# A hybrid decoder block on eight cores: who multiplies the modulation weights, in what order loads and copies run, where the output projection begins, and how decay sums are formed

**Profile.** The page is one execution under the profiler, slowest core; times in us unless marked ns, Lnnn a source line. Parts: engine busy times, 40 slices in busy tenths (PEclk is TensorE's granted clock), DMA queues, the critical chain, the costliest instruction groups (busy, mean ns, idle before and its releaser), DMA issues.

```text
span 517.8 us, 8269 instructions; the slowest of 8 cores (515.3 to 517.8 us)
## 1 busy us (share of the span) xinstructions
PE 455.5 (88%) x3108; PEld 404.4 (78%) x3108; DVE 349.4 (67%) x599; ACT 272.1 (53%) x524; POOL 137.6 (27%) x75
## 2 busy tenths in 40 slices
PE   6599189899699899999678959899999999999993
PEld 4367168898588677876468848899999999999992
DVE  2766466754788988888653872676667667698533
ACT  1714474971575576574514554465666566544420
POOL 1044503000000000000210630355545554463432
PEclk9799589999799899999779989899999999999997
DMA  8974393361464566563840730455565566669902
GB/s 214 341 273 159 125 274 136 112 204 41 135 232 157 204 250 211 199 241 122 283 166 0 235 91 2 157 154 178 186 192 185 172 184 189 193 206 295 311 7 81
DMA packets 26215, 91.86 MB, mean 177 GB/s; under 512 B 3136, under 2 KB 4416, under 8 KB 26048
## 3 DMA queue, kind: packets, MB, share of 16 engines
q1 hardware_dynamic: 26176, 91.35, 54.5%
HBM read 90.29 MB, written 1.05 MB: 176 GB/s over the span
## 4 chain that ended last, share of the span: by engine, by line
PE 56%; DVE 24%; ACT 9%; issue 5%; DMA 3%; SPq 1%; POOL 1%; DVEq 0%; ACTq 0%; POOLq 0%
PE ps L497 35%; PE ps L754 9%; DVE stage L1104 6%; PE ps L481 3%; DMA KEPT_X<-xc 3%; DVE ring L1117 2%; DVE ring L1133 2%; PE ps L515 2%; PE ps L628 1%; DVE pFI L1280 1%; DVE WP L1125 1%; ACT ring L811 1%; PE ps L736 1%; ACT ring L788 1%; DVE SM L1315 1%
## 5 line engine op out<-in xcount | busy, mean ns | idle before, releaser
L406 POOL TENSOR_TENSOR ring<-stage,ring 128x1024 fp32r<-128x1024 f32 x36 | 104.0, 2889 | 303.0 <-ACT ring L788 302.6
L497 PE MATMUL ps<-H,ring 128*128 128x258 f32 (+2 forms) x1296 | 165.3, 290 | 7.7 <-DVE H L1450 4.1
L497 PEld LDWEIGHTS ps<-H,ring 128*128 128x128 f32 x1296 | 163.0, 192 | 9.6 <-issue 8.8
L481 PE MATMUL ps<-WP,ring 128*128 128x512 f32 x408 | 100.8, 404 | 3.2 <-DVE WP L1125 3.2
L788 ACT ACTIVATE ring<-stage 128x1024 fp32r<-128x1024 f32 x84 | 85.7, 1050 | 31.1 <-DMA stage<-wu 12.8
L481 PEld LDWEIGHTS ps<-WP,ring 128*128 128x128 f32 x408 | 77.7, 194 | 21.7 <-issue 5.0
L1117 DVE TENSOR_TENSOR ring<-stage,ring 128x1024 fp32r<-128x1024 f32 x48 | 64.5, 1344 | 19.8 <-ACT ring L788 15.7
L754 PE MATMUL ps<-HID,ring 128*128 128x256 f32 x528 | 64.2, 283 | 0.9 <-DVE HID L1478 0.5
L754 PEld LDWEIGHTS ps<-HID,ring 128*128 128x128 f32 x528 | 63.6, 192 | 1.5 <-DVE HID L1478 0.7
L1104 DVE SCALAR_TENSOR_TENSOR stage<-stage,CT 128x1024 f32<-128x1024 f32 x32 | 44.7, 1397 | 3.6 <-DMA stage<-wada 1.6
L1058 ACT ACTIVATE cv<-ps,PARS 128x256 f32<-128x256 f32 x44 | 24.2, 557 | 33.8 <-PE ps L497 33.8
(11 more groups left out here) (234 smaller groups left out, 580.5 us busy)
## 6 DMA issues: line engine op xcount, KB each, us to landing
stage<-wu SPq DMA_DIRECT2D x86, 512.0 KB, 4.8
stage<-wada SPq DMA_DIRECT2D x48, 512.0 KB, 5.0
stage<-xc SPq DMA_DIRECT2D x13, 512.0 KB, 4.7
stage<-xt SPq DMA_DIRECT2D x13, 512.0 KB, 4.8
W<-wfi SPq DMA_DIRECT2D x4, 512.0 KB, 16.4
KEPT_X<-xc SPq DMA_DIRECT2D x3, 512.0 KB, 10.5
XR<-xr SPq DMA_DIRECT2D x1, 1032.0 KB, 10.1
out<-M SPq DMA_DIRECT2D x4, 256.0 KB, 2.4
```

The lines of the kernel that those rows point to most:

```text
L406: pool.tensor_tensor(lo, raw(it), hi.bitcast(fp32), ALU.subtract).then_inc(s["lo_p"], 1)
L481: ins = mm(ps[:, bank(it), :], x[:, a, k, :], WP[:, z, k, :], start=(k == 0 and not a and not z), stop=(k == KD - 1 and z == 1))
L497: ins = mm(ps[:, bank(it), 0:n], w[:, a, k, :], rhs(z, k), start=(k == 0 and not a and not z), stop=(k == KD - 1 and z == 1))
```

**Starting point.**

| what | value |
|---|---|
| median of 3 runs | 521.35 us (520.88 to 553.82) |
| the profiled execution | 520.32 us, span 517.8 us on the slowest core |
| busy share of the span | TensorE 88%, VectorE 67%, ScalarE 53%, GpSimd 27% |
| 40 to 60 us | TensorE busy 12.46 us, VectorE 9.74, granted clock 0.84, DMA share 0.52 |
| 200 to 220 us (loop) | TensorE busy 19.86 us, VectorE 16.97, granted clock 1.00 |
| 240 to 260 us (end of the loop) | TensorE busy 14.37 us, VectorE 14.69, granted clock 0.83 |
| 100 to 120 us (before the loop) | TensorE busy 20.00 us, VectorE 11.30 |

**Task.**

```python
mod = silu(c) @ w_ada + b_ada                       # 6 x 1024
sh1, sc1, gt1, sh2, sc2, gt2 = split(mod, 6)
h = rms_norm(x, g_pre_mix) * (1 + sc1) + sh1        # x: 2048 x 1024, fp32
hq, hf, hi, hgate, pv, aq, ak, av = split(h @ w_in)
o_a = hgrn2(hq, hf, hi, hgate)    # gated linear recurrence, chunks of 64, 4 heads of 64:
                                  # state = exp(sum log f) * state + k^T v over all earlier tokens
o_b = pool_mixer(pv)              # causal average pools
o_c = sink_swa_attention(aq, ak, av)                # window 128, 8 heads of 64
mix = concat(o_a, o_b, o_c) @ w_out
x = x + gt1 * rms_norm(mix, g_post_mix)
h = rms_norm(x, g_pre_ffn) * (1 + sc2) + sh2
u = causal_conv3(h @ w_up) + conv_b;  g, v = split(u)
x = x + gt2 * rms_norm((gelu(g) * v) @ w_down, g_post_ffn)
```

**Patch.** Shift blocks 1 and 3, which GpSimd multiplied and ScalarE summed, go to VectorE like the other six. The four kept pieces of x are loaded ahead of the first part of `wfi` and of `ada` 10 and 11; ScalarE makes the third scaled part of `WP` before it waits for the statistics, and the high half of weight block 0 before the first H. Four later modulation blocks are summed ahead of the loop, so that its slots hold 20 instead of 24, and the take, softplus and logs of past tile 0 move ahead of it too. The logs of the decays are split into two fp32r halves (a copy on ScalarE, a subtraction on VectorE), and each triangular matmul is two fp32r passes where it was one in fp32. Three output units begin with their four attention blocks before the recurrence's last matmuls (`o_mm`). Buffers are placed anew so that this fits.

```diff
-SHIFT_ON_POOL = (1, 3)
-ADA_SLOTS = (1, 1, 1, 1, 2, 2, 2, 2, 2, 2, 2, 2, 2, 2)
+ADA_EARLY = 4
+ADA_SLOTS = (1, 1, 1, 1, 1, 2, 2, 2, 1, 2, 2, 1, 2, 1)
-ORDER = [("ada", 8), ("ada", 9), ("f", 0), ("m", 0), ("m", 1), ("ada", 10), ("ada", 11), ("m", 2), ("m", 3), ("f", 1),
+ORDER = [("ada", 8), ("ada", 9), ("m", 0), ("m", 1), ("f", 0), ("m", 2), ("m", 3), ("ada", 10), ("ada", 11), ("f", 1),
...
-ORDER += [("w", 2), ("w", 3), ("c", 0)] + [("w", u) for u in range(4, U_OUT)] + [("x", KEPT), ("x", KEPT + 1)]
+ORDER += [("w", 2), ("w", 3), ("c", 0)] + [("w", u) for u in range(4, U_OUT)] + [("ada", i) for i in ADA_LATER[:2]] + [("x", KEPT)]
+ORDER += [("ada", i) for i in ADA_LATER[2:ADA_EARLY]] + [("x", KEPT + 1)]
...
# GpSimd
-            pool.wait_ge(s["ct_ready"], 1)
-            modulated(SHIFT_ON_POOL[0])
             low(0)
-            modulated(SHIFT_ON_POOL[1])
             low(1)
...
# TensorE
                 if i:
                     pe.wait_ge(s["pba"], i)
-                    mm(ps[:, 4, 0:256], TRI[:, 1, :], pL[:, (i - 1) % 3, :], start=False, stop=True, skip_group_check=True)
+                    for z in range(2):
+                        mm(ps[:, 4, 0:256], TRI[:, 1, :], pL[:, (i - 1) % 3, z, :], start=False, stop=True, skip_group_check=True)
...
+            pe.wait_ge(s["att_ready"], 2 * NC)
+            for o in range(PV_BANK + 1):
+                unit(U_OUT + o, mixed, EXT, ks=range(4))
             pe.wait_ge(s["intra_mm"], 1)
...
             for o in range(EARLY):
-                unit(U_OUT + o, mixed, EXT, ks=range(KD - 2))
+                unit(U_OUT + o, mixed, EXT, ks=range(4 if o <= PV_BANK else 0, KD - 2))
...
# ScalarE
             high_kept(0)
+            high_kept(1)
             fi_high(0)
-            for p in range(1, KEPT):
-                high_kept(p)
+            high_kept(2)
+            high_kept(3)
             fi_high(1)
+            fi_high(2)
             act.wait_ge(s["stat_mm"], 1)
             inv_rms(ps[:, 5, 0:KWIN], KWIN, D, RB[:], "rb_ready")
-            fi_high(2)
             fi_high(3)
...
-            summed(0)
-            h_high(0)
             high(0)
-            summed(1)
-            h_high(1)
             act.wait_ge(s["xn_ready"], KEPT)
             high(1)
+            h_high(0)
+            h_high(1)
...
+            def past_log_high(i):
+                act.wait_ge(s["plog_32"], i + 1)
+                act.activation(pL[:, i % 3, 0, :], pX[:], ACT.Copy).then_inc(s["plog_hi"], 1)
...
# VectorE
                 for i in ADA_SHIFT[two]:
-                    if i in SHIFT_ON_POOL:
-                        dve.wait_ge(s["mod_a"], SHIFT_ON_POOL.index(i) + 1)
-                    else:
-                        modulation(i, in_psum)
+                    modulation(i, in_psum)
...
+            def past_log_low(i):
+                dve.wait_ge(s["plog_hi"], i + 1)
+                tt(pL[:, i % 3, 1, :], pX[:], pL[:, i % 3, 0, :].bitcast(fp32), ALU.subtract).then_inc(s["plog"], 1)
...
                 for a in ada_of_slot(i):
                     modulation(a)
+                if 1 <= i < PAST:
+                    past_log_low(i)
```

More of the change, by code:

```diff
@@ L70 @@
 ADA_LATER, ADA_LAST = list(range(2 * KD, 5 * KD)), list(range(5 * KD, 6 * KD))
-SHIFT_ON_POOL = (1, 3)
-ADA_SLOTS = (1, 1, 1, 1, 2, 2, 2, 2, 2, 2, 2, 2, 2, 2)
-assert sum(ADA_SLOTS) == len(ADA_LATER)
+ADA_EARLY = 4
+ADA_SLOTS = (1, 1, 1, 1, 1, 2, 2, 2, 1, 2, 2, 1, 2, 1)
+assert ADA_EARLY + sum(ADA_SLOTS) == len(ADA_LATER)
 GATE_AFTER = {u: ADA_LAST[(u - U_DOWN - 4) // 2] if (u - U_DOWN - 4) // 2 < KD else None for u in range(U_DOWN + 4, UNITS)}
-ada_of_slot = lambda i: ADA_LATER[sum(ADA_SLOTS[:i]):sum(ADA_SLOTS[:i + 1])] if i < len(ADA_SLOTS) else []
-ORDER = [("ada", 8), ("ada", 9), ("f", 0), ("m", 0), ("m", 1), ("ada", 10), ("ada", 11), ("m", 2), ("m", 3), ("f", 1),
+ada_of_slot = lambda i: ADA_LATER[ADA_EARLY + sum(ADA_SLOTS[:i]):ADA_EARLY + sum(ADA_SLOTS[:i + 1])]
+ORDER = [("ada", 8), ("ada", 9), ("m", 0), ("m", 1), ("f", 0), ("m", 2), ("m", 3), ("ada", 10), ("ada", 11), ("f", 1),
          ("ada", 12), ("ada", 13), ("f", 2), ("ada", 14), ("ada", 15), ("f", 3), ("ada", 0), ("ada", 1), ("w", 0),
          ("ada", 2), ("ada", 3), ("w", 1), ("ada", 4), ("ada", 5), ("ada", 6), ("ada", 7)]
-ORDER += [("w", 2), ("w", 3), ("c", 0)] + [("w", u) for u in range(4, U_OUT)] + [("x", KEPT), ("x", KEPT + 1)]
+ORDER += [("w", 2), ("w", 3), ("c", 0)] + [("w", u) for u in range(4, U_OUT)] + [("ada", i) for i in ADA_LATER[:2]] + [("x", KEPT)]
+ORDER += [("ada", i) for i in ADA_LATER[2:ADA_EARLY]] + [("x", KEPT + 1)]
 for _i in range(PAST):
@@ L178, in hymba_core @@
         early0 = sb("early0", [P, 2, KD, P], f32r, early_at)
+        early1 = sb("early1", [P, 2, KD, P], f32r, early_at)
         early_at.close()
[L180 to L183, removed]
+        early_at = ExitStack()
+        sb("early0_place", [P, 2 * KD * P], fp32, early_at)
+        LAST_X = sb("LAST_X", [P, D], fp32, early_at)
+        early_at.close()
+        early_at = ExitStack()
+        pFI = sb("pFI", [P, 3, 512], fp32, early_at)
+        pT = sb("pT", [P, 256], fp32, early_at)
+        pX = sb("pX", [P, 256], fp32, early_at)
+        pL = sb("pL", [P, 3, 2, 256], f32r, early_at)
+        TRI = sb("TRI", [P, 2, P], f32r, early_at)
+        early_at.close()
+        sb("early_place", [P, 4 * KD * P])
         tmp_at = ExitStack()
@@ L263, in hymba_core @@
         VA = sb("VA", [P, 4, P])
[L264 to L267, removed]
         ps = ctx.enter_context(nc.psum_tensor("ps", [P, 8, 512], fp32))
@@ L272, in hymba_core @@
         names += [f"fi_loaded{i}" for i in range(4)] + [f"kept{i}" for i in range(KEPT)]
-        names += """c_exp c_rep c_mm ct_ready mod_done mod_p mod_a ab_ready sh_ready sh_rep consts zr_zero aq_zero fi_hi fi_lo bias_mm bias_ready hi_x hi_w lo_x lo_y lo_v lo_p split_done
+        names += """c_exp c_rep c_mm ct_ready mod_done ab_ready sh_ready sh_rep consts zr_zero aq_zero fi_hi fi_lo bias_mm bias_ready hi_x hi_w lo_x lo_y lo_v lo_p split_done
           sq_done r_done act_steps dve_steps pool_steps sq_x stat_mm rb_ready r_mm xn_ready h_hi h_ready
@@ L277, in hymba_core @@
           av_evac v_tr v_ready k_copied aq_evac s_mm s_max probs p_norm p_tr pt_ready pv_mm att_hi att_ready
-          pfi psp plog tri pb_mm pba pkd past_mm intra_mm o_mm o_sq o_gated on_mm on_r mix_ready g_evac g_exp
+          pfi psp plog plog_32 plog_hi tri pb_mm pba pkd past_mm intra_mm o_mm o_sq o_gated on_mm on_r mix_ready g_evac g_exp
           pv_evac pool_ready pool_mm pool_t32 m_sq m_added m_stat m_r x1_ready x1_sq x1_stat x1_r h2_xn h2_hi h2_ready
@@ L408, in low @@
                 pool.sem_inc(*freed(it))
[L410 to L413, removed]
             pool.wait_ge(s["rb_ready"], 1)
@@ L436, in _ @@
             pool.wait_ge(s["con_loaded"], 16 * 5)
+            pool.wait_ge(s["split_done"], SPLIT["w", 1] + 1)
             step(pool.tensor_tensor(TRI[:, 0, :], ccol("newer"), ccol("ident"), ALU.add))
-            pool.tensor_tensor(TRI[:, 1, :], ones[:], TRI[:, 0, :], ALU.subtract).then_inc(s["tri"], 1)
+            pool.tensor_tensor(TRI[:, 1, :], ones[:], TRI[:, 0, :].bitcast(fp32), ALU.subtract).then_inc(s["tri"], 1)
             for u in range(U_OUT, U_UP):
@@ L593, in past_decay @@
                     pe.wait_ge(s["pba"], i)
-                    mm(ps[:, 4, 0:256], TRI[:, 1, :], pL[:, (i - 1) % 3, :], start=False, stop=True, skip_group_check=True)
+                    for z in range(2):
+                        mm(ps[:, 4, 0:256], TRI[:, 1, :], pL[:, (i - 1) % 3, z, :], start=False, stop=True, skip_group_check=True)
                 pe.wait_ge(s["plog"], i + 1)
-                mm(ps[:, 4, 0:256], TRI[:, 0, :], pL[:, i % 3, :], start=(i == 0), stop=True, skip_group_check=True)\
-                    .then_inc(s["pb_mm"], 1)
+                for z in range(2):
+                    ins = mm(ps[:, 4, 0:256], TRI[:, 0, :], pL[:, i % 3, z, :], start=(i == 0 and not z), stop=True, skip_group_check=True)
+                ins.then_inc(s["pb_mm"], 1)
             def past_state(i):
@@ L625, in _ @@
             pe.wait_ge(s["sh_rep"], 1)
-            pe.wait_ge(s["mod_done"], 2 * KD - len(SHIFT_ON_POOL))
+            pe.wait_ge(s["mod_done"], 2 * KD)
             for k in range(KD):
@@ L699, in _, with mixed @@
             mm(ps[:, 6, 0:EXT], PW[:, 1, :], PV[:, 1, ext], start=True, stop=True).then_inc(s["pool_mm"], 1)
+            def mixed(z, k):
+                k = MIX_ORDER[k]
+                return MIXB[:, z, k, :] if k < 4 else MIXA[:, z, k - 4, :]
+            pe.wait_ge(s["att_ready"], 2 * NC)
+            for o in range(PV_BANK + 1):
+                unit(U_OUT + o, mixed, EXT, ks=range(4))
             pe.wait_ge(s["intra_mm"], 1)
@@ L707, in _ @@
             ins.then_inc(s["o_mm"], 1)
-            def mixed(z, k):
-                k = MIX_ORDER[k]
-                return MIXB[:, z, k, :] if k < 4 else MIXA[:, z, k - 4, :]
```

(55 more changed lines are left out.)

**Estimate beforehand.** VectorE's chain was taken to bound the start, VectorE the loop with TensorE close behind, and waits for the state its end. 521.35 - 11 - 1.5 - 3 = 505.9, put at 507 us for waits appearing elsewhere, range 501 to 512.5.

**Effect.** The kernel now needs 3.0% less time.

The changed kernel took 505.37 us (504.07 to 507.10 in four runs) against 521.56 us for the kernel before in the same session: ratio 0.9696, interval 0.9653 to 0.9738. The prediction said 507 us, range 501 to 512.5.

What follows compares the result with a forecast made beforehand.

Steps and rivals of the forecast that it cites:

- The start was forecast at 11 us: Start of the kernel, bound by a chain through VectorE: 11 us come off, between 7 and 15.
- the two shift products on VectorE would remove a wait of 8.59 us: Start: VectorE's 8.59 us wait for shift blocks 1 and 3 goes, for two products of about 1.3 us.
- half should go: Start: half goes of VectorE's 3.70 us wait for the third scaled part and slow operations of 5.09 and 2.31 us.
- The loop was forecast at 1.5 us: Loop: fewer products and tile 0's work leaving, against new subtractions and shorter triangular passes, take 1.5 us off.
- VectorE sets the pace: Loop: VectorE is the limit, with TensorE close behind, busy 19.86 of 20 us.
- Tile 0's work was put at 2 us: Loop, first slot: moving tile 0's work out saves some 2 us.
- Four products were put at 1.23 us: Loop slots: four products of 1.23 us each leave VectorE's work.
- the new subtractions were charged at their full 0.42 us in 13 slots: Loop: splitting the logs adds 13 VectorE subtractions of about 0.42 us.
- mostly beside the limit: Loop: TensorE's triangular passes, 0.43 us from one to the next, may halve, mostly without setting the pace.
- The output was forecast at 3 us: Loop's end: 36 attention matmuls, about 4.4 us, run while TensorE waits for the state; 3 us come off.
- 2 forecast: Loop's end: the attention matmuls placed ahead delay the twenty state matmuls by about 2 us.
- The stated way to the other side: Start and loop: loads and the added subtraction in a VectorE-bound loop give back the start's gain, ending at 522 us.

**Why the time came out near the forecast, and which terms did not.**

The kernel went from 521.56 to 505.37 us, and 507 us was forecast. The main cause is that VectorE's chain, which set the pace both in the start and in the loop, lost work and waits at its tightest places. Two parts carry most of it. With the four later modulation products and the work of the first tile of other tokens (tile 0) put back into the loop the kernel took 514.2 us, 8.8 more than with the whole change. With the two shift products put back on GpSimd and ScalarE it took 511.2 us, 5.8 more. The early start of the output projection is worth 1.7 us (507.1 without it), the new order of loads and copies about 1 us (506.4), which is not clear of the scatter. The split of the decay logs costs: without it the kernel took 499.0 us, 6.4 less.

Taken one by one these add up to 10.9 us and not to 16.2. Stage by stage, in means of the eight cores, they come close. The bias was done 8.6 us earlier; the shift products make 6.6 of it and the order 1.4. The loop was 4.9 us shorter; the work taken out of it makes 7.9 less 3.4 for the split. From the last take (VectorE's first operation on a finished tile) to the mix it was 4.2 us less; the early start makes 2.8, the work taken out of the loop 2.4, less 1.1 in the kernel with the split. The rest of the gap lies ahead of the loop and behind the mix, where the kernels differ in TensorE's granted clock rather than in work.

**The start was forecast at 11 us, and 7.1 us are left of it when the loop begins.** This term was mis-sized.

- That the two shift products on VectorE would remove a wait of 8.59 us for two products of 1.3, about 6 us, was right: with them back the 8.59 us wait came back and the bias was done 6.6 us later.
- The other half, "half should go" of a wait of 3.70 us and of slow operations of 5.09 and 2.31 us, failed. The wait shrank to 0.88 us, and the pair of the third part took 1.41 us. But VectorE came so much earlier to the next part that it met GpSimd's products there: 2.35, 1.20 and 4.83 us, where these operations take 0.16, 0.16 and 1.41 us when GpSimd is idle. With the old order put back, the first shift product started 1.35 us later, and no more. The inputs of these operations are all in SBUF, as are those of GpSimd's operations. In the same trace a VectorE product with one operand in PSUM takes 1.21 us beside a GpSimd operation (42.78 and 42.76). The Trainium skill, SBUF — State Buffer, section "Who interferes with whom", has it that a VectorE instruction with two SBUF inputs contends with a GpSimd instruction that reads SBUF. The trace agrees, with a 0.16 us operation taking 2.35. By that rule a new order helps only if it takes such operations out of GpSimd's way, and this one did not.
- 1.5 us of the start were gone again before the loop. The four early products stand there, but they are not the reason: the stretch from the bias to the loop took 46.1 us on every core whose granted clock from 80 to 100 us was 1.00, and 47.6 us on every core where it was 0.91, in the kernel with the early products and in the one without them. Before, all eight cores were at 1.00, after, all eight at 0.91. Why the clock fell there was not isolated. The forecast had no term for it.

**The loop was forecast at 1.5 us and gave 4.9 between its first product and the last take.** That VectorE sets the pace was right, and so was the sign. The sizes were off. Tile 0's work was put at 2 us; it was 3.6 us (8.8 us from the loop's first VectorE product to the take of tile 1 became 5.2), since ScalarE's softplus had stood ahead of a copy for which VectorE waited 2.43 us. Four products were put at 1.23 us; three of them left this stretch, and they cost 1.37 each with the gaps around them. And the new subtractions were charged at their full 0.42 us in 13 slots, 5.5 us; in twelve slots they took 3.4 us. In a slot with two products the subtraction of 0.43 us moved the next take by 0.22 us, for VectorE had idled 0.26 us there.

**That the shorter triangular matmuls would lie "mostly beside the limit" is right, and stronger than put.** With the low half of the logs left out, 0.28 us for a matmul, and with fp32, 0.59 us, a slot takes 8.70 us either way. The split spends 0.43 us of the engine that sets the pace to save time on one that does not.

**The output was forecast at 3 us and gave 4.2.** The step itself held: TensorE did the 36 matmuls in 4.67 us ahead of the state matmuls. The forecast had 4.4 at the pace of 12 in 1.6, which makes 4.8. VectorE's first operation on the state matmuls' result stood 2.4 us later behind the last take than in the kernel with the late start (2 forecast), and at the end TensorE waited 0.35 us for the recurrence's part of the mix. Taking this part back alone costs 2.8 us at the first copy of the mix, and the next stage was then 0.8 shorter. The other 1.4 us fit the product that left the last slot, which the forecast had put in the loop; this is by subtraction, and the cores of the changed kernel lie between 26.6 and 29.1 us in this stretch, lower where the granted clock at the loop's end was 0.81 than where it was 0.62 to 0.69.

So the forecast's sum of 15.5 us was near by luck in its sizes: a start too large stood against a loop and an output too small. The stated way to the other side was that loads and the added subtraction eat the gain. Of the loads one wait of 1.28 us showed; the subtraction cost 3.4 us in the loop, and the gain there outweighed it.

**What to carry to other kernels.**

Charge an operation to the engine that sets the pace, not to the one it speeds up: a split of operands that halves a matmul costs time where VectorE is the limit. Here 0.28 or 0.59 us for the matmul made no difference, and the subtraction did. When an operation is slow only beside another engine's work, moving it earlier is worth only what the collision, met at its new place, leaves. A small task on the critical engine is worth the wait behind it too: look at what another engine does with its result before it serves the next item. And before a stretch's loss is put down to the work that was moved into it, compare the cores at one granted clock.

**What was not expected.**

The kernel without the split of the decay logs was 6.4 us faster, of which only 3.4 lie between the takes, where its 12 subtractions stand; 1.1 us lie between the last take and the mix, and the rest in stretches where the two kernels differ little. Most of this rest goes with the granted clock. Ahead of the loop three cores of the kernel without the split took 46.1 us at 1.00 and five 47.6 us at 0.91, as in the other kernels. From the last take to the mix it took 26.1 to 27.0 us on its cores, and the changed kernel 26.6 us on its three cores at 0.81. The mean granted clock of the profiled cores was 0.956 to 0.973 without the split and 0.943 to 0.962 with it. Whether the split itself lowers the clock is not shown.

A ScalarE task of 1.35 us (three activations of softplus) ahead of a copy cost VectorE 2.43 us of waiting in the loop's first slot, more than the take that both serve (0.74 us).
